# Values visits of an attention stage moved from even slots to odd slots, ahead of that slot's scores

**Profile.** One profiled execution on the slowest core, in us unless ns is written; L12 is line 12 of the kernel. 1 busy time (PEld: TensorE's weight loads), 2 busy tenths in 40 slices (PEclk: granted clock), 3 DMA queues, 4 the chain that ended last, 5 costly groups with the idle time before them and its releaser, 6 DMA issues.

```text
span 838.7 us, 15687 instructions
## 1 busy us (share of the span) xinstructions
PE 826.2 (99%) x6326; PEld 770.9 (92%) x6326; DVE 605.2 (72%) x1076; ACT 464.1 (55%) x701; POOL 113.8 (14%) x133
## 2 busy tenths in 40 slices
PE   7999999999999999999999999999999999999996
PEld 6899999999899999988889998998998999999885
DVE  5675788987786877765676568888797687777554
ACT  5675866663456655543447576756545475555440
POOL 1503910006300000000000067000180000000000
PEclk9999999999999999999999999999999999999999
DMA  9959643344579766475847694443467767764731
GB/s 307 240 131 280 192 137 117 136 152 151 165 189 240 197 193 184 160 244 175 267 114 190 127 333 118 145 131 122 151 185 198 190 190 195 200 189 151 250 115 50
DMA packets 190265, 150.98 MB, mean 180 GB/s; under 512 B 32653, under 2 KB 164337, under 8 KB 189937
## 3 DMA queue, kind: packets, MB, share of 16 engines
q1 hardware_dynamic: 181120, 143.09, 57.9%
q10 hardware_dynamic: 9072, 6.90, 3.0%
HBM read 148.63 MB, written 1.06 MB: 178 GB/s over the span
## 4 chain that ended last, share of the span: by engine, by line
PE 92%; DMA 2%; DVE 2%; POOLq 1%; SPq 1%; ACT 1%; ACTq 1%; POOL 1%; issue 0%; DVEq 0%
PE ps L672 28%; PE ps L674 27%; PE ps L673 27%; PE ps L955 3%; PE ps L986 2%; PE ps L967 2%; POOLq L1989 1%; DMA decay<-decay_rows 1%; DMA raw<-w_in 1%; PE ps L730 1%; DVE w_lo L1499 1%; ACTq L1203 0%; ACT w_hi L1154 0%; PE ps L1052 0%; POOL rel_first L1986 0%
## 5 line engine op out<-in xcount | busy, mean ns | idle before, releaser
L1499 DVE TENSOR_TENSOR w_lo<-raw,w_hi 128x2048 fp32r<-128x2048 f32 (+2 forms) x140 | 303.2, 2167 | 111.5 <-ACT w_hi L1154 111.4
L672 PE MATMUL ps<-xt_hi,w_hi 128*128 128x256 f32 x1232 | 344.9, 280 | 0.0
L673 PE MATMUL ps<-xt_lo,w_hi 128*128 128x256 f32 x1232 | 340.6, 276 | 0.0
L674 PE MATMUL ps<-xt_hi,w_lo 128*128 128x256 f32 x1232 | 340.5, 276 | 0.0
L1154 ACT ACTIVATE w_hi<-raw 128x2048 fp32r<-128x2048 f32 (+3 forms) x142 | 253.0, 1786 | 77.9 <-PE ps L674 71.0
L672 PEld LDWEIGHTS ps<-xt_hi,w_hi 128*128 128x128 f32 x1232 | 231.3, 188 | 3.3 <-issue 2.0
L673 PEld LDWEIGHTS ps<-xt_lo,w_hi 128*128 128x128 f32 x1232 | 231.7, 188 | 0.0
L674 PEld LDWEIGHTS ps<-xt_hi,w_lo 128*128 128x128 f32 x1232 | 231.3, 188 | 0.0
L672 PE MATMUL ps<-w_hi,ht_hi 128*128 128x512 f32 x176 | 68.6, 390 | 0.0
L674 PE MATMUL ps<-w_hi,ht_lo 128*128 128x512 f32 x176 | 68.5, 389 | 0.0
L673 PE MATMUL ps<-w_lo,ht_hi 128*128 128x512 f32 x176 | 68.5, 389 | 0.0
(11 more groups left out here) (252 smaller groups left out, 1276.1 us busy)
## 6 DMA issues: line engine op xcount, KB each, us to landing
raw<-ffn_w_up SPq DMA_DIRECT2D x88, 512.0 KB, 5.2
raw<-w_in SPq DMA_DIRECT2D x84, 512.0 KB, 5.5
raw<-ffn_w_down SPq DMA_DIRECT2D x32, 512.0 KB, 4.0
raw<-w_branch SPq DMA_DIRECT2D x24, 512.0 KB, 4.4
raw<-w_out SPq DMA_DIRECT2D x16, 512.0 KB, 4.6
raw<-ffn_w_down SPq DMA_DIRECT2D x24, 256.0 KB, 3.0
decay<-decay_rows ACTq DMA_DIRECT2D x2, 1024.0 KB, 8.6
ln_g<-ln_g ACTq DMA_DIRECT2D x4, 512.0 KB, 3.5
```

The lines of the kernel that those rows point to most:

```text
L672: pe.matmul(dst, a_hi, b_hi, start=first, stop=False)
L673: pe.matmul(dst, a_hi, b_lo, start=False, stop=False)
L674: return pe.matmul(dst, a_lo, b_hi, start=False, stop=last)
L1499: ins = dve.tensor_tensor(low, panel_raw(l, p)[0:n, cols], panel_hi(l, p)[0:n, cols].bitcast(F32), ALU.subtract)
```

**Starting point.**

- time, median of 3: 839.23 us (839.09 to 839.39)
- profiled execution: 840.46 us, span 838.7 us, granted clock 0.998
- busy: TensorE / VectorE / ScalarE / GpSimd: 826.2 / 605.2 / 464.1 / 113.8 us
- share of the chain that ended last: TensorE 92%, DMA 2%, VectorE 2%, the rest 1% or less each
- attention slots of layer 0, 86 to 204 us: TensorE 118.0, VectorE 99.1, ScalarE 74.9 us busy of 118.0
- one `outputs_hi` on ScalarE, one `outputs_lo` on VectorE: 0.60 us, 0.68 us

**Computes.**

```python
for l in range(DEPTH):                     # DEPTH = 2
    z = x @ w_in[l]                        # split into queries, keys, values, gate_logit
    # for each branch, block of 128 queries and head:
    s = einsum('bqhd,bkhd->bhqk', q, k) * scale + bias     # masked
    p = softmax(s, axis=-1)
    o = einsum('bhqk,bkhd->bqhd', p, v)    # "values"
    proj = einsum('bsnc,ncd->bsnd', stack([o_mla, o_fox, o_dsa]), w_branch[l])
    merged = sum(sigmoid(gate_logit + b_gate) * proj, over the branches)
    x = layernorm(ALPHA * x + merged @ w_out[l])
    x = layernorm(ALPHA * x + conv_glu_ffn(x))
```

**Change tried.** The first five values visits of a layer move one slot later, to slots 7, 11, 15, 19 and 23, and there they stand between the gate tile and the scores, together with the transpose of the identity that goes before each. The sixth stays in slot 26. `outputs_hi` and `outputs_lo` follow one slot after each visit, so the first five go from slots 7, 11, 15, 19, 23 to slots 8, 12, 16, 20, 24, at the same place in the text of the slot.

```diff
-        def fourth_slot_pairs(s, lag):
-
-            return [i // 2 for i in even_slot_pair(s, lag) if i % 2]
+        def values_in(s):
+
+            return {LAST_SLOT: [PAIRS // 2 - 1]}.get(s, [(s - 7) // 4] if s % 4 == 3 and 7 <= s < SLOTS else [])
@@ TensorE
-                    for i in even_slot_pair(s, LAG_S):
-                        scores(l, i)
-                    for i in even_slot_pair(s, LAG_T):
-                        turn_probs(l, i)
-                    for g in fourth_slot_pairs(s, LAG_V):
+                    for g in values_in(s):
                         if s < SLOTS:
 
                             pe.transpose(ps[:, B_QK, 0:P], ident[:], ident[:])
...
                             pe.transpose(ps[:, B_S[0], 0:P], ident[:], ident[:])
                         values(l, g)
+                    for i in even_slot_pair(s, LAG_S):
+                        scores(l, i)
+                    for i in even_slot_pair(s, LAG_T):
+                        turn_probs(l, i)
@@ ScalarE
-                    for g in fourth_slot_pairs(s, LAG_V + 1):
+                    for g in values_in(s - 1):
                         outputs_hi(l, g)
```

**Effect.** Run time went up by 0.6%.

The changed kernel took 844.51 us (844.05 to 844.63), the kernel before 839.16 us beside it: ratio 1.006, interval 1.0048 to 1.0072. The profiled execution of the changed kernel took 844.55 us; its trace is 4.1 us longer than the trace of before (842.8 against 838.7 us). That profiled execution of before had taken 840.46 us, just above the 838.9 to 840.3 us of 25 further runs of the kernel before (median 839.68 us), so the two traces show a little less than the medians do.

A forecast was written before the change was run, and what follows sets the result against it. TensorE was taken to bound the attention slots, with 92% of the chain. 839.2 - 2.5 (turns saved) + 4.4 (late merges) + 0.3 (slot 20) gave about 841.4 us, range 840.0 to 842.6.

The forecast's parts named there:

- The direction: Whole kernel: slower than before, given 0.65, against 0.27 for the same and 0.08 for faster.
- the main cause: Slot 24: the fifth visit's copies, high after ScalarE's exponentials, then low, delay VectorE's first merges to near 183.0 us.
- that stall: Branch stage: merges some 2.2 us later, nearly all reaching TensorE, some 1.4 us at u = 3; 4.4 us over two layers.
- the gain: Attention slots: each of ten moved visits saves one exit and one entry, 0.25 us net, 2.5 us over two layers.
- its 0.3 us for slot 20: Slot 20: the low copy now precedes the normalisation and may add 0.1 to 0.2 us a layer; 0.3 in the sum.
- The way named for the other side: Turns cost more, 0.5 us a visit, and the merge delay is half absorbed: about 837 us; no chance of its own.

**Why the prediction was wrong.**

**The direction and the main cause were right.** The forecast was slower, 841.4 us within 840.0 to 842.6; the kernel took 844.51 us, 839.16 before. The main cause of the slowdown is that the copies of the fifth values visit now stand in slot 24 ahead of VectorE's first merges: VectorE waits 1.53 us for ScalarE, which is in its exponentials, then spends 0.6 us on the low copy, and TensorE's branch tiles wait for the merges behind it: the two branch stages together took 4.57 us longer. With those two copies alone moved to slot 25 the time fell from 844.5 to 839.68 us, which is also the median of 25 further runs of the kernel before. With the fifth visit alone moved in the kernel before, it rose from 839.68 to 843.41 us.

**The size of that stall was right.** It was put at 2.2 us a layer, 4.4 us in all, with about 1.4 us of it ahead of tile u = 3, the first branch tile that needs a merge to be done. The traces show 2.35 and 2.22 us, with a gap of 1.36 us ahead of u = 3. With ScalarE's copy put ahead of its exponentials the kernel took 840.66 us and the branch stage lost only 0.6 us a layer: that is the low copy's own time, and the rest had been the wait for ScalarE.

The Trainium skill, "PSUM — Partial Sum Buffer", section "Engine vs sequencer instructions", says that the queues of ScalarE and VectorE are strict first in, first out. The trace agrees: VectorE stood idle for 1.53 us, until 182.66 us, at the waiting low copy, with the merge of tile u = 0 right behind it, though TensorE had finished that tile's product before 180 us.

**The step that failed is the gain.** It was sized at 0.25 us for each of the ten moved visits, 2.5 us, by reading the wide distances at the scores and after a visit as the price of a turn between fp32r and plain fp32 matmuls. The slots where the visits moved gave nothing: slots 6 to 23 got 0.11 and 0.06 us longer, where the forecast, with its 0.3 us for slot 20, had 2.2 us less over both layers. Three things make that up, per layer.

1. A moved visit saved 0.2 us ahead of the scores of the branches with 64-row operands (three visits: slots 6 and 7 went from 8.88 to 8.68 us), and nothing ahead of those with 96 rows (two visits: slots 10 and 11 took 9.19 us in both kernels). The first gate matmuls of slots 6 and 8 in the kernel before:

```profile
103.69 0.37 PE L672 MATMUL ps<-xt_hi,w_hi 128*128 128x256 f32 x1
...
112.57 0.37 PE L672 MATMUL ps<-xt_hi,w_hi 128*128 128x256 f32 x1
```

   and in the changed kernel:

```profile
103.80 0.37 PE L672 MATMUL ps<-xt_hi,w_hi 128*128 128x256 f32 x1
...
112.48 0.37 PE L672 MATMUL ps<-xt_hi,w_hi 128*128 128x256 f32 x1
```

   In the kernel before, gate matmuls are followed by 64-row scores after 0.21 us and by 96-row scores after 0.12 us, hardly more than the 0.11 us inside the gate tile, though both are turns from fp32r to fp32. So on the way in the type is not what costs. The prediction had read the entry into 64-row scores only, and took it for all ten. On the way out the wide first step is no mark of a turn either: the first two gate matmuls stand 0.22 to 0.23 us apart behind a visit, but two fp32r matmuls behind a plain wait, with no turn and no change of shape, stand 0.22 us apart too. In the changed kernel, branch tile u = 3 begins:

```profile
183.74 0.38 PE L672 MATMUL ps<-ot_hi,w_hi 128*128 128x256 f32 x1 [1.36 <-DVE merged L1681]
183.96 0.28 PE L673 MATMUL ps<-ot_lo,w_hi 128*128 128x256 f32 x1
```

   TensorE's timeline of the kernel before, 96-row scores, transposes, next gate tile:

```profile
127.31 1.47 PE L955 MATMUL ps<-km_t,qm_t 96*128 96x128 f32 x8
128.62 0.82 PE L967 MATMUL ps<-ident,prob 128*128 128x128 f32 x6
129.19 0.37 PE L672 MATMUL ps<-xt_hi,w_hi 128*128 128x256 f32 x1
```

   and of the changed kernel, with the visit in front:

```profile
126.36 0.82 PE L986 MATMUL ps<-pts_odd,fv 128*64 128x256 f32 x8
127.11 1.58 PE L955 MATMUL ps<-km_t,qm_t 96*128 96x128 f32 x8
128.53 0.82 PE L967 MATMUL ps<-ident,prob 128*128 128x128 f32 x6
129.10 0.36 PE L672 MATMUL ps<-xt_hi,w_hi 128*128 128x256 f32 x1
```

   Scores to transposes take 1.42 us behind the visit against 1.31 behind a gate tile: what the saved exit gave, the scores took back.

2. The 48 gate matmuls after each of the two visits ahead of 96-row scores (slots 12 and 13, 16 and 17) start 0.1178 instead of 0.1135 us apart, at the same granted clock of 1.00: 0.2 us each. With these two visits put back in the kernel whose late copies had brought it to 839.68 us, the step was 0.1135 again and the time fell by 0.82 us, to 838.86. Why the step changes is not known; traffic of the DMA engines does not explain it, as they were busier in the stretches at the faster step (0.46 to 0.60 of the time) than in those at the slower one (0.14 to 0.24).

3. In slot 20 VectorE makes the low copy ahead of the normalisation, and TensorE waits for the probabilities in slot 21. Slots 20 and 21 went from 7.12 to 7.43 us; the prediction had allowed 0.1 to 0.2 us for it. In the changed kernel, VectorE and then TensorE:

```profile
167.12 0.69 DVE L1663 TENSOR_TENSOR ot_lo<-ps,ot_hi 128x512 fp32r<-128x512 f32 x1
167.72 0.17 DVE L1646 RECIPROCAL rinv<-rsum 128x4 f32<-128x4 f32 x1
```

```profile
168.67 0.92 PE L967 MATMUL ps<-ident,prob 128*128 128x128 f32 x6 [0.20 <-DVE prob L1651]
```

Per layer that is -0.6 + 0.4 + 0.3, about +0.1 us, which is what the slots show.

The Trainium skill, "TensorEngine Tiling (Array Packing)", section "Key Properties", says that a change of tiling mode drains TensorE. Counted by the tile shapes that the rows print, and with 96 rows taken as the full 128, a visit and its neighbouring 64-row scores had four changes of shape before (into the values, out of them, into the scores, out of them) and have three now; with 96-row scores it is two before and two now. The trace agrees in the totals, one saved change and 0.2 us against none and 0. No run here isolates it, and the 0.22 us step behind a plain wait came without a change of shape.

**The forecast sum put right.** 839.2 - 1.2 (six visits at 0.2) + 4.6 (branch stage) + 0.6 (slot 21) + 0.8 (slower gate matmuls) is 844.0 us, against 844.5 measured. The half microsecond left is not traced; runs of the kernel before alone lie between 838.8 and 840.3 us, and from 839.68, the median of 25 of them, the same sum gives 844.5.

The way named for the other side, 0.5 us saved at each visit and half the stall absorbed, was wrong on both counts: a visit saved 0.2 us at most, and the stall was not absorbed, as the branch stages lost 4.57 us where 4.4 had been forecast.

**What to carry to other kernels.**

When a copy moves by one slot, look at the slot it lands in on every engine that has a hand in it: the same place in the loop body had 2.3 us of other work behind the row minima in one slot and none in another, and there a copy that waits for another engine holds up all that follows it in the queue. Price a turn for each pair of neighbours that the order really brings together, from the distance between starts in the trace, and not from one pair for all; look also for a place without a turn, as a wide first step can stand there too. A saving of 0.2 us at each of many places can be lost to the pace of the matmuls that follow, so compare whole stretches and not only the seam.

**What was not expected of the hardware.**

In the attention and branch stages of the six kernels traced here, runs of fp32r matmuls with 256 columns go at one of two paces at the same granted clock of 1.00, about 0.1135 or 0.118 us from start to start; each stretch between two interruptions mostly keeps one. For some stretches the pace goes with what stands ahead of them: the gate matmuls of slots 12 and 13 and of slots 16 and 17 took the slower one in both layers of the three kernels where a values visit stood ahead of the 96-row scores before them, and the faster one in both layers of the other three. For others no such link shows: the 168 branch matmuls after the sixth visit, layer 0, stand in the same order in all six. They went at 0.118 us in the kernel before, at 0.1135 in the changed kernel, and in the kernel with the late copies the first half at one and the second at the other. Over 168 matmuls the step makes 0.7 us. Each kernel has one trace, so whether the pace also changes from one execution of a kernel to the next is not shown. 0.7 us is as large as half the spread of the kernel before, and enough to hide or feign an effect of 0.1%.
